# A new order at the end of each layer's last block: sums of squares between the last products, residual and norm in halves

### What is the reference?

```python
def _rmsnorm(x, g=None):
    xf = x.astype(jnp.float32)
    y = xf * lax.rsqrt(jnp.mean(xf * xf, axis=-1, keepdims=True) + EPS)
    ...

def _modulate(x, g, shift, scale):
    return _rmsnorm(x, g) * (1.0 + scale[:, None, :]) + shift[:, None, :]

def _residual(x, y, g, gate):
    return x + gate[:, None, :] * _rmsnorm(y, g)

def reference(...):
    for l in range(DEPTH):
        ...
        hp = _modulate(xp, g_pre_mix[l], mp[0], mp[1])
        ...                       # mixer of layer l: projections of hp first
        fp, cbp = _conv_ffn(hp, buf_p, w_up[l], conv_w[l], conv_b[l], w_down[l])
        xp = _residual(xp, fp, g_post_ffn[l], mp[5])
        xs = _residual(xs, fs, g_post_ffn[l], ms[5])
```

### What was edited?

TensorE multiplies thirds 0 and 1 of the last unit, sums third 0's squares, multiplies six of third 2's eight blocks, sums third 1, multiplies the last two blocks and sums third 2. In layer 0 the pre-norm sums of thirds 1 and 2 move behind the second and the fifth of the nine projection pieces. ScalarE takes each root right after its third's squares, and squares thirds 1 and 2 of the new x in separate halves. VectorE does third 0's residual in two halves around the last two additions, and residuals 1 and 2 in halves between the normalisations and low parts.

```diff
--- before.py
+++ after.py
@@ -809,6 +809,7 @@
     FIRST = 3
     A_TAKES = 2 * FIRST + KB - FIRST
     A_ADDS = 2 * (FIRST - 1) + KB - FIRST
+    SPLIT = 6
     with ExitStack() as stack:
         k = Kit(nc, stack, tag)
         NSL = 3
@@ -1117,8 +1118,8 @@
                 last.then_inc(even_summed if u < KB - 1 else used, 1)
             pe.wait_ge(made, NEXT)
             pe.wait_ge(lod, FB)
-            for n in range(NT):
-                for u in range(KB):
+            def odd(n, us):
+                for u in us:
                     at = n * KB + u
                     if at == 0:
                         pe.wait_ge(even_added, KB - 1)
@@ -1140,11 +1141,15 @@
                                                 start=(c == 0 and b == 0), stop=(c == KB // 2 - 1 and b == 1))
                     last.then_inc(y_summed, 1)
 
-            for n in range(NT):
-                end_sum(n)
+            odd(0, range(KB))
+            odd(1, range(KB))
+            end_sum(0)
+            odd(2, range(SPLIT))
+            end_sum(1)
+            odd(2, range(SPLIT, KB))
+            end_sum(2)
             if w_next is not None:
                 pre_sum(e, 0)
-                pre_sum(e, 1)
                 for q in range(FIRST * NT):
                     n, u = divmod(q, FIRST)
                     if n == 0:
@@ -1157,8 +1162,8 @@
                         pe.wait_ge(n_taken, q - 5)
                     piece_of((NEXT + u) % NSL, bank[:, q % 6, 0:TT], n).then_inc(
                         used if n == NT - 1 else n_done, 1)
-                    if q == FIRST - 1:
-                        pre_sum(e, 2)
+                    if q in (FIRST - 2, 2 * FIRST - 2):
+                        pre_sum(e, n + 1)
                 for u in range(FIRST, 2 * KB):
                     pe.wait_ge(made, NEXT + u + 1)
                     pe.wait_ge(n_taken, FIRST * NT + u - FIRST - 1 if u > FIRST else 6)
@@ -1237,11 +1242,17 @@
             def mid_root(j, free=None, free_at=0):
                 reciprocal_root(m, j, free, free_at, m.summed, j + 1)
 
+            def square_half(nm, n, h):
+                act.wait_ge(nm.x_made, 2 * n + h + 1)
+                if nm.spec_pre is not None:
+                    nc.scalar.activation(half(nm.x[n], h), half(third(y, n), h), ACT.Square).then_inc(nm.x_squared, 1)
+
             def square(nm, n):
-                for h in range(2):
-                    act.wait_ge(nm.x_made, 2 * n + h + 1)
-                    if nm.spec_pre is not None:
-                        nc.scalar.activation(half(nm.x[n], h), half(third(y, n), h), ACT.Square).then_inc(nm.x_squared, 1)
+                square_half(nm, n, 0)
+                square_rest(nm, n)
+
+            def square_rest(nm, n):
+                square_half(nm, n, 1)
                 act.dma_start(nm.x_out[:, :, n * TT:(n + 1) * TT], third(y, n)).then_inc(nm.x_stored[n], 16)
 
             def shift(nm, n):
@@ -1396,10 +1407,10 @@
                 reciprocal_root(e, e.pre[n], e.x_made, 2 * n + 2, e.summed, n + 1)
 
             end_squares(0)
+            end_root(0)
             end_squares(1)
-            end_root(0)
+            end_root(1)
             end_squares(2)
-            end_root(1)
             if w_next is None:
                 end_root(2)
                 for n in range(NT):
@@ -1408,9 +1419,10 @@
             round_unit(NEXT + 2)
             square(e, 0)
             end_root(2)
-            square(e, 1)
             pre_root(0)
+            square_half(e, 1, 0)
             shift(e, 0)
+            square_rest(e, 1)
             pre_root(1)
 
             def next_first(q):
@@ -1419,10 +1431,11 @@
                 act.wait_ge(e.x_stored[n], 16)
                 nc.scalar.activation(third(y, n)[:, u, :], bank[:, q % 6, 0:TT], ACT.Copy).then_inc(n_taken, 1)
 
-            square(e, 2)
+            square_half(e, 2, 0)
             shift(e, 1)
             for q in range(FIRST):
                 next_first(q)
+            square_rest(e, 2)
             pre_root(2)
             next_first(FIRST)
             shift(e, 2)
@@ -1501,12 +1514,12 @@
             def add_third(u):
                 add_squares(A_TAKES + u + 1, A_ADDS + u, sqt, sq[u % 2][:, 0:TT])
 
-            def residual(nm, n, between=None):
+            def residual(nm, n, between=None, hs=(0, 1)):
 
                 pc_, ys = prompt_cols(n), third(y, n)
                 j = nm.post[n]
                 dve.wait_ge(nm.rooted, j + 1)
-                for h in range(2):
+                for h in hs:
                     yh = half(ys, h)
                     for b in range(h * HB, (h + 1) * HB):
                         last = nc.vector.scalar_tensor_tensor(
@@ -1712,22 +1725,31 @@
                 add_even(u)
             if w_next is not None:
                 rest_unit(NEXT)
-            for n in range(NT):
-                for u in range(KB):
-                    add_odd(n, u)
-                if n == 0 and w_next is not None:
-                    rest_unit(NEXT + 1)
+            for u in range(KB):
+                add_odd(0, u)
+            if w_next is not None:
+                rest_unit(NEXT + 1)
+            for u in range(KB):
+                add_odd(1, u)
+            for u in range(SPLIT):
+                add_odd(2, u)
+            residual(e, 0, hs=(0,))
+            for u in range(SPLIT, KB):
+                add_odd(2, u)
+            residual(e, 0, hs=(1,))
             if w_next is None:
-                for n in range(NT):
-                    residual(e, n)
+                residual(e, 1)
+                residual(e, 2)
                 return
-            residual(e, 0, NEXT + 2)
-            residual(e, 1)
+            rest_unit(NEXT + 2)
+            residual(e, 1, hs=(0,))
             normalise(e, 0)
             low_part(e, 0)
-            residual(e, 2)
+            residual(e, 1, hs=(1,))
+            residual(e, 2, hs=(0,))
             normalise(e, 1)
             low_part(e, 1)
+            residual(e, 2, hs=(1,))
             normalise(e, 2)
             low_part(e, 2)
             for u in range(FIRST, 2 * KB):
```

### What does the profiler show before the change?

One profiled execution on the slowest core, in us unless ns is written; L12 is line 12 of the kernel. 1 busy time (PEld: TensorE's weight loads), 2 busy tenths in 40 slices (PEclk: granted clock), 3 DMA queues, 4 the chain that ended last, 5 costly groups with the idle time before them and its releaser, 6 DMA issues. The chain is left out here.

```text
span 3231.5 us, 50504 instructions
## 1 busy us (share of the span) xinstructions
PE 2977.9 (92%) x19632; PEld 2739.9 (85%) x19632; DVE 1485.2 (46%) x2311; ACT 1070.3 (33%) x1988; POOL 92.8 (3%) x128
## 2 busy tenths in 40 slices
PE   6999977897999999999998989588799999999996
PEld 4899953445999999999987989376699999999996
DVE  4243035565564544444466100465565544444546
ACT  4111113346453323333334111343544233333232
POOL 0000000000000000000000000251000000000000
PEclk9999987898999999999999999898899999999998
DMA  5333177772321111111123211333531111111113
GB/s 231 125 125 128 44 290 252 278 267 78 124 81 47 39 45 52 45 39 52 39 73 132 73 64 44 137 131 112 174 117 51 46 52 43 41 52 39 45 46 112
DMA packets 144554, 320.40 MB, mean 99 GB/s; under 512 B 12481, under 2 KB 77858, under 8 KB 136114
## 3 DMA queue, kind: packets, MB, share of 16 engines
q1 hardware_dynamic: 103730, 249.68, 22.1%
q10 hardware_dynamic: 40704, 69.09, 6.0%
HBM read 273.08 MB, written 45.64 MB: 99 GB/s over the span
## 5 line engine op out<-in xcount | busy, mean ns | idle before, releaser
L250 PE MATMUL f_acc<-h_hi,f_hi 128*128 128x352 f32 x1632 | 537.3, 329 | 14.7 <-issue 6.6
L250 PE MATMUL f_acc<-h_hi,f_lo 128*128 128x352 f32 x1632 | 532.2, 326 | 0.0
L250 PE MATMUL f_acc<-h_lo,f_hi 128*128 128x352 f32 x1632 | 529.1, 324 | 0.0
L250 PE MATMUL f_acc<-m_hi,f_hi 128*128 128x352 f32 x1248 | 410.4, 329 | 8.0 <-DVE m_lo L1481 3.7
L250 PE MATMUL f_acc<-m_hi,f_lo 128*128 128x352 f32 x1248 | 406.5, 326 | 0.0
L250 PE MATMUL f_acc<-m_lo,f_hi 128*128 128x352 f32 x1248 | 404.1, 324 | 0.0
L250 PE MATMUL f_acc<-f_ghi,f_hi 128*128 128x352 f32 x1056 | 342.8, 325 | 7.3 <-DVE y L1658 6.8
L250 PE MATMUL f_acc<-f_glo,f_hi 128*128 128x352 f32 x1056 | 340.1, 322 | 0.0
L250 PE MATMUL f_acc<-f_ghi,f_lo 128*128 128x352 f32 x1056 | 339.6, 322 | 0.0
L250 PEld LDWEIGHTS f_acc<-h_hi,f_hi 128*128 128x128 f32 x1632 | 310.9, 190 | 17.8 <-issue 11.4
L1651 DVE TENSOR_TENSOR y<-y,f_acc 128x1056 f32<-128x1056 f32 x160 | 200.2, 1251 | 263.9 <-PE f_acc L250 263.9
(11 more groups left out here) (366 smaller groups left out, 4984.8 us busy)
## 6 DMA issues: line engine op xcount, KB each, us to landing
f_st<-w_ffn SPq DMA_DIRECT2D x132, 512.0 KB, 3.4
kt<-cache_k SPq DMA_DIRECT2D x128, 256.0 KB, 5.0
vt<-cache_v SPq DMA_DIRECT2D x64, 256.0 KB, 5.7
att_vt<-cache_v SPq DMA_DIRECT2D x64, 256.0 KB, 6.4
gla_ada_w<-w_ada SPq DMA_DIRECT2D x14, 1024.0 KB, 7.0
x<-y ACTq DMA_DIRECT2D x9, 1408.0 KB, 6.0
ret_ada_w<-w_ada ACTq DMA_DIRECT2D x12, 1024.0 KB, 7.8
y<-w_qkv SPq DMA_DIRECT2D x10, 1024.0 KB, 6.1
```

Source lines behind the costliest of these rows:

```text
L250: last = nc.tensor.matmul(out, a(kk), b(kk), start=(n == 0), stop=(n == 3 * nk - 1))
```

### What were the times without the change?

| | |
|---|---|
| time, median of 3 runs | 3232.51 us (3229.04 to 3234.13) |
| the profiled execution | 3233.39 us, span 3231.5 us |
| TensorE matmul busy | 2977.9 us, 92% of the span |
| VectorE busy | 1485.2 us, 46% |
| ScalarE busy | 1070.3 us, 33% |
| granted TensorE clock, mean | 0.958 |
| end of layer 0's block and start of the next projection | about 1661 to 1750 us of the span |
| end of layer 1's block | about 3178 us to the end |

### Faster or slower?

Change in run time: +0.6%.

The changed kernel takes 3250.77 us (median of 6 runs, 3246.53 to 3253.26) against 3231.84 us for the kernel before (6 runs): ratio 1.006, 95% interval 1.005 to 1.0071, so 18.9 us slower. The profiled execution took 3250.86 us with a span of 3248.7 us. TensorE's busy time is 2977.8 us (2977.9 before) and VectorE's 1485.9 (1485.2), with 50504 instructions in both kernels: no work was added; waiting was.

What follows compares the result with a forecast made beforehand. TensorE was taken to bound the kernel, waiting at these layer ends on a chain through VectorE and ScalarE. Terms 15 - 1.5 - 1 were given as 12 us slower: 3244 us, range 3233 to 3251.

Steps and rivals of the forecast that it cites:

- 15 us of waits in layer 0: Layer 0's projection: third 2 starts near 47 us after the projection's start instead of 32, so 15 us later.
- Third 0 to third 1 takes 24 us: Layer 0: sum 1 behind two pieces ends at 15, root at 16, normalise and low part 8.2, third 1 at 24.
- Third 1 to third 2 takes 23 us: Layer 0: third 1 at 24, two pieces until 32, sum 2 ends at 37, root 38, third 2 near 47.
- a slip in my sum: Layer 0: root at 38, then normalise and low part with sample columns about 10, written as third 2 near 47.
- Third 2's start is where the loss ends: Layer 0: third 2 starts 15 us later, in a stretch that TensorE bounds afterwards; no further loss was counted.
- Third 0 starts 1.5 us earlier: Layer 0: projection starts at about 1716.5 instead of 1718.09, a gain of 1.5 us despite the later weight load.
- Layer 1 gains about 1 us: Layer 1's end: first residual half starts near 3199 instead of 3202.74; waits take part back, about 1 us gained.
- The strongest way to the other side: Layer 0: VectorE's halves fill the pieces' time, third 1 starts 4 us earlier; with layer 1 3226 us; faster 0.10.

### Why the prediction had the side and the mechanism right and the size too small

The main cause of the 18.9 us is the place of two sums in TensorE's own order. The columns are worked on in three thirds, and a piece is one weight unit times one third. In layer 0 the pre-norm sums of thirds 1 and 2 stand behind the second and the fifth of the nine projection pieces. The root, the normalisation and the low part of a third can't start before its sum. So two pieces, 9.8 and 9.7 us long, delay a chain that from the end of the sum took 9.4 us for third 1 and 11.0 us for third 2. TensorE has one piece to fill that time and then waits for the chain: 5.6 us ahead of third 1 and 7.1 us ahead of third 2. Before, the third sum was made in time in which TensorE waited anyway.

With these two sums alone put back, the kernel took 3237.86 us, 1.0022 of the kernel before (1.0012 to 1.0031), where the change is at 1.006. With the VectorE and ScalarE order alone put back it stayed at 1.0066 (3254.27 us); with both put back it was at 1.0007 (0.9997 to 1.0017; 3233.42 us). The last two differ in the sums' place alone, by 20.8 us.

The forecast was 3244 us, 3233 to 3251, for a kernel before of 3232.51 us: 12 us slower, at most 18.5. It added 15 us of waits in layer 0 and took off 1.5 us for an earlier start of the projection there and 1 us in layer 1. Measured were 18.9 us, just above what the range allowed. Point by point, with the prediction's step ahead of each:

- *Third 0 to third 1 takes 24 us: two pieces in 10, a sum ending at 15, a root at 16, normalise and low part 8.2.* Right: 24.11 us, with the sum ending 14.7 us after third 0's start.
- *Third 1 to third 2 takes 23 us.* Too small, 25.65 us (from 1742.00 to 1767.65). I let the two pieces run at the full clock, 8 us; they took 9.7, because TensorE had waited 5.6 us and its first 4 us afterwards went at a granted clock of 0.50. The other 1 us is a slip in my sum: a root at 38 and about 10 us behind it make 48, and I wrote 47. From the end of the sum (1756.61) to the start of third 2 it took 11.0 us, as these terms had it (1 and 10).
- *Third 2's start is where the loss ends.* Wrong: its first piece again ran at the low clock. ScalarE took it 6.74 us after it started. Before, the first piece of third 1, which ran at a granted clock of 1.00, was taken 4.2 us after its start (1738.31 to 1742.52, the row below). That is 2.5 us more that the sum did not have. In the first piece of third 0 I had counted the low clock, since it shows in the kernel before, but not behind the waits that the change itself makes.

```profile
1742.52 0.46 ACT L1420 ACTIVATE y<-f_acc 128x352 f32<-128x352 f32 x1 [4.34 <-PE f_acc L250]
```

- *Third 0 starts 1.5 us earlier.* Wrong: it starts 47.13 us after VectorE's first addition of the last unit, against 46.59, so 0.5 us later, which is 2.0 us in the sum. That the next weight unit would land late was right: ScalarE waited for it for 5.59 us, until 1699.36. What I left out is that TensorE waits there too and makes the first pre-norm sum partly at the low clock, in 6.58 us. With this unit loaded ahead of x's third 1, and the rest as in the changed kernel, that sum took 4.90 us without a wait before it, third 0 started 7 us earlier, and the kernel took 3245.24 us.
- *Layer 1 gains about 1 us.* The side was right, the size was 0.5: the residual started 3.5 us earlier, and the split additions (1.97 us) and a later transfer of x (0.94 us) took the rest.

The failed step is thus the size of two terms. The 15 us of waits were about 5 us short (2.65 + 2.5), mainly because the low clock behind the new waits was put at nothing, and the 1.5 us of gain at the front was a loss of 0.5. With these, and half a us less in layer 1, the forecast of 12 us becomes 19.7; the traces give 20.4 and the medians 18.9. The strongest way to the other side, halves that fill the pieces' time so that third 1 starts 4 us earlier, did not happen: VectorE stood idle for 7.87 us waiting for the root, with all the halves done that stand ahead of it in its program.

What the halves' order costs by itself is less sure. With the two sums put back and the halves kept, the kernel is at 1.0022, with both put back at 1.0007; the difference is 4.4 us by the medians and 2.6 us by the stretch in one trace each. The cause seen in the trace is that third 1's second residual half comes after third 0's low part, so a sum placed early waits for it (9.35 us). With the sums late, the same order costs nothing that can be measured (1.006 with the halves, 1.0066 without).

What the new order of the last products and sums can bring in layer 0 stays open. With the weight unit loaded ahead of x's third 1, third 0 started 39.87 us after the first addition, 6.7 us earlier than in the kernel before. But that kernel still had the late sums, and none was run with the early load and the sums put back.

### What carries over to other kernels?

When a reduction feeds a chain on other engines, look at what stands ahead of it in its own engine's program: independent work that is done ahead of a sum can't cover the chain behind the sum. Count for each part of the data the time from the end of its sum to its first product, and the work still left for that time; here chains of 9.4 and 11.0 us had one piece of 4 us each to cover them. And a buffer's release that moves later moves every load queued behind it, even those that did not need that buffer: here a weight load stood behind a load of x that waits for the last product, and it was issued at 1691.07 us and not at 1682.30.

### What did the runs show of the hardware that I had not expected?

A wait can cost TensorE more than its length. The 5.56 us wait was followed by 4 us at a granted clock of 0.50, in which 14 matmuls ran and not about 25. Behind the 7.15 us wait the clock was 0.50 for 4 us and 0.81 for the next 4.3; the first piece there was taken 6.74 us after it started, where a piece behind a short wait in the kernel before was taken after 4.2.

Short waits did not all come out the same. In the kernel before, the wait of 1.39 us ahead of third 1 was followed by matmuls every 0.16 us, at a granted clock of 1.00. With the sums and the halves both put back, the wait there was 1.93 us, and the clock fell less than 1 us after TensorE had started again: 0.70 for 2 us, then 0.50 for 2. So the length of the last wait alone did not tell which clock followed.
